# Four column quarters, three in one PSUM bank, and a last row in three pieces, at the end of an 8-core expert layer

**Profile.** How to read it: one execution, slowest core, us unless ns; L and a number is a source line. 1 busy time by engine, 2 the same in 40 slices (tenths; PEclk the granted TensorE clock), 3 DMA queues, 4 the chain that set the end, 5 groups by cost and what they waited for, 6 DMA issues and landing times.

```text
span 435.5 us, 4060 instructions; the slowest of 8 cores (431.3 to 435.5 us)
## 1 busy us (share of the span) xinstructions
PE 266.5 (61%) x1720; PEld 115.6 (27%) x1720; DVE 138.9 (32%) x264; ACT 51.2 (12%) x134; POOL 34.3 (8%) x40
## 2 busy tenths in 40 slices
PE   3999999999788899765852406333233323332265
PEld 1344444444245554131320201111011100111033
DVE  4523000000732300030360398234432443334453
ACT  1531000000403200000100021000000000000001
POOL 1000000000000000000032004111111011113000
PEclk9999999999969658966675658555555555555558
DMA  8999999999999999999999999999999999999980
GB/s 234 329 336 349 335 345 340 331 340 343 344 339 335 334 344 330 345 347 342 348 330 329 345 348 348 334 348 351 342 348 342 348 342 339 346 351 343 342 287 32
DMA packets 16225, 143.50 MB, mean 330 GB/s; under 512 B 1820, under 2 KB 2204, under 8 KB 4032
## 3 DMA queue, kind: packets, MB, share of 16 engines
q1 hardware_dynamic: 10832, 75.77, 51.2%
q0 software_dynamic: 5040, 67.11, 44.5%
q10 hardware_dynamic: 336, 0.37, 0.4%
HBM read 142.99 MB, written 0.26 MB: 329 GB/s over the span
## 4 chain that ended last, share of the span: by engine, by line
DMA 45%; PE 39%; DVE 9%; SPq 4%; ACT 1%; issue 1%; DVEq 0%; ACTq 0%
DMA ring<-in_peer_uv,rows 31%; DMA ring<-in_w_pq 10%; PE psum L416 7%; PE psum L408 7%; SPq L324 4%; PE psum L375 4%; DMA ring<-in_w_wo 3%; DVE ring L1126 3%; PE psum L398 3%; PE psum L575 3%; PE psum L693 2%; PE psum L459 2%; PE psum L433 2%; PE psum L699 1%; DMA square<-in_rows 1%
## 5 line engine op out<-in xcount | busy, mean ns | idle before, releaser
L693 PE MATMUL psum<-ring,hT 128*32 128x256 f32 x496 | 56.5, 602 | 117.9 <-ACT hT L830 117.9
L1126 DVE SCALAR_TENSOR_TENSOR ring<-ring,psum 128x2048 f32<-128x2048 f32 x32 | 72.9, 2287 | 94.7 <-DMA ring<-in_peer_uv,rows 92.6
L693 PEld LDWEIGHTS psum<-ring,hT 128*32 128x32 f32 x496 | 17.7, 152 | 156.3 <-ACT hT L830 142.8
L338 POOL DMA_INDIRECT ring<-in_peer_uv,rows x30 | 28.2, 942 | 346.4 <-DVE rows L1105 218.8
L642 PE MATMUL psum<-ring,qpT 128*32 128x256 f32 x256 | 25.4, 545 | 24.0 <-DMA ring<-in_w_pq 23.4
L416 PE MATMUL psum<-ring,hT 128*128 128x512 f32 x64 | 34.9, 626 | 0.0
L408 PE MATMUL psum<-ring,hT 128*64 128x512 f32 x128 | 30.2, 615 | 0.0
L826 ACT ACTIVATE acted<-dot 128x1 f32<-128x1 f32 x32 | 6.5, 203 | 153.3 <-DVE ring L1126 153.3
L969 DVE COPY qp<-psum 128x512 f32<-128x512 f32 x1 | 0.7, 694 | 70.2 <-PE psum L433 70.2
L375 PE MATMUL psum<-square,ckv 36*128 36x512 f32 (+1 forms) x18 | 15.3, 1044 | 7.3 <-DMA square<-in_rows 7.3
L642 PEld LDWEIGHTS psum<-ring,qpT 128*32 128x32 f32 x256 | 9.3, 144 | 39.0 <-DMA ring<-in_w_pq 31.1
(11 more groups left out here) (200 smaller groups left out, 245.1 us busy)
## 6 DMA issues: line engine op xcount, KB each, us to landing
ring<-in_w_ch SPq DMA_DIRECT2D x16, 1024.0 KB, 22.9
ring<-in_w_wo SPq DMA_DIRECT2D x16, 1024.0 KB, 26.8
ring<-in_w_pq SPq DMA_DIRECT2D x16, 1024.0 KB, 32.2
ring<-in_w_b SPq DMA_DIRECT2D x8, 1024.0 KB, 20.6
ring<-in_w_kvq SPq DMA_DIRECT2D x8, 960.0 KB, 20.7
ring<-in_w_uq SPq DMA_DIRECT2D x3, 768.0 KB, 17.1
ring<-in_x_all SPq DMA_DIRECT2D x2, 1024.0 KB, 8.7
ring<-in_w_uk SPq DMA_DIRECT2D x2, 1024.0 KB, 14.6
```

The costliest lines, as they stand in the source:

```text
L338: pool.indirect_dma_start(o, None, table, bass.IndirectOffsetOnAxis(ap=index, axis=0)).then_inc(done, 16)
L693: last = mm(ps[h][rows_of(j), 0:HALF_W], mixing[:, g, :], v_part(g)[:, j, h], start=False, stop=False)
L1126: nc.vector.scalar_tensor_tensor(out=slot("u", g), in0=slot("u", g), scalar=1.0, in1=h1_rows, op0=ALU.mult, op1=ALU.mult, accum_out=dot[:, ...
```

**Old kernel.**

| | before |
|---|---|
| time, median of 3 runs | 436.58 us (435.78 to 453.24) |
| profiled execution: its own time | 437.29 us |
| profiled execution: span of the slowest core (core 7) | 435.5 us |
| spans of the 8 cores | 431.3 to 435.5 us |
| busy share of TensorE / VectorE / ScalarE | 61% / 32% / 12% |
| HBM traffic | 143.5 MB, mean 330 GB/s |
| share of the chain that ended last: DMA / TensorE / VectorE | 45% / 39% / 9% |

**Computes.**

```python
idx = i1 * N_KEYS + i2                      # 8 heads x 16 experts for each token
g = jax.nn.softmax(best_s, axis=-1)
u = expert_u[idx]
a = jax.nn.gelu(jnp.einsum('thkd,td->thk', u, xb).astype(jnp.float32), approximate=False)
w = (g * a).astype(xb.dtype)
return jnp.einsum('thk,thkd->td', w, expert_v[idx])
...
h = layer_norm(DEEPNORM_ALPHA * h + f, ln2_g[layer], ln2_b[layer])
```

**Change tried.** The columns of v are laid out in four quarters of 128 columns (per head group j) and not in two halves. The output's 512 columns lie side by side in PSUM from column 128 on: 384 of them in bank 0, 128 in bank 1. Tile 31's v arrives as a half row and two quarter rows, each with its own semaphore, so its matmuls are 4 of 256 columns and twice 4 of 128. bn_stats runs over 384 and 128 columns. The matmuls that nobody reads are 6 in place of 10. VectorE computes one index column more.

```diff
@@ -63,8 +63,9 @@
 RING = 15
 PAIRS = RING // 2
 BN = 6
-HALF_W = W // 2
-WARM_MATMULS = 10
+QUARTER_W = W // 4
+MOST_W = W - QUARTER_W
+WARM_MATMULS = 6
 
 
 class Columns:
@@ -180,7 +181,7 @@
         best, bi = sb("best", [P, TOPK]), sb("bi", [P, TOPK], U32)
         bhl, bhlf = sb("bhl", [P, 2, TOPK], U32), sb("bhlf", [P, 2, TOPK])
         key = sb("key", [P, 2, TOPK])
-        row_f, rows, late_rows = sb("row_f", [P, TOPK]), sb("rows", [P, TILES], U32), sb("late_rows", [P, 5], U32)
+        row_f, rows, late_rows = sb("row_f", [P, TOPK]), sb("rows", [P, TILES], U32), sb("late_rows", [P, 6], U32)
         gate, gsum = sb("gate", [P, TOPK]), sb("gsum", [P, 4])
         dot, acted = sb("dot", [P, TILES]), sb("acted", [P, TILES])
 
@@ -214,13 +215,16 @@
         ps = [psum[:, b * 512:(b + 1) * 512] for b in range(8)]
         h1_rows = psum[:, 4 * 512:8 * 512]
 
+        out_rows = psum[:, QUARTER_W:QUARTER_W + W]
+        out_most, out_rest = out_rows[:, 0:MOST_W], out_rows[:, MOST_W:W]
+
         ident, same_token = EARLY.cut(early, "ident"), EARLY.cut(early, "same_token")
 
 
         landed = [sem(f"landed{s}") for s in range(RING)]
         gathered = [sem(f"gathered{s}") for s in range(PAIRS)]
         late_u_landed = [sem(f"late_u{g}_landed") for g in LATE]
-        next_to_last_v_landed, last_v_landed = sem("next_to_last_v_landed"), [sem(f"last_v{h}_landed") for h in range(2)]
+        next_to_last_v_landed, last_v_landed = sem("next_to_last_v_landed"), [sem(f"last_v{h}_landed") for h in range(3)]
         early_loaded, rows_loaded, middle_loaded = sem("early_loaded"), sem("rows_loaded"), sem("middle_loaded")
         blocks_made, rows_spread, rows_copied = sem("blocks_made"), sem("rows_spread"), sem("rows_copied")
 
@@ -257,7 +261,7 @@
         best_shifted, gate_exped, rows_ready, gated = (sem("best_shifted"), sem("gate_exped"), sem("rows_ready"),
                                                        sem("gated"))
         gelu_done, mixing_ready = sem("gelu_done"), sem("mixing_ready")
-        first_half_done = sem("first_half_done")
+        most_done = sem("most_done")
         out_ready, stored = sem("out_ready"), sem("stored")
 
         def pair(g):
@@ -345,13 +349,15 @@
 
             half_rows = peer_uv.rearrange("e (h n) -> (e h) n", h=2)
             quarter_rows = peer_uv.rearrange("e (h n) -> (e h) n", h=4)
+            eighth_rows = peer_uv.rearrange("e (h n) -> (e h) n", h=8)
             for i, g in enumerate(LATE):
                 wait_pair_free(pool, g)
                 gather(slot("u", g), half_rows, late_rows[:, i:i + 1], late_u_landed[i])
             gather(slot("v", LATE[0]), half_rows, late_rows[:, 2:3], next_to_last_v_landed)
+            gather(slot("v", LATE[1])[:, 0:D // 2], quarter_rows, late_rows[:, 3:4], last_v_landed[0])
             for h in range(2):
-                gather(slot("v", LATE[1])[:, h * D // 2:(h + 1) * D // 2], quarter_rows, late_rows[:, 3 + h:4 + h],
-                       last_v_landed[h])
+                lo = (2 + h) * D // 4
+                gather(slot("v", LATE[1])[:, lo:lo + D // 4], eighth_rows, late_rows[:, 4 + h:5 + h], last_v_landed[1 + h])
 
         @block.tensor
         def _(pe):
@@ -677,10 +683,11 @@
             score_keys(1)
 
 
-            for h in range(2):
-                mm(ps[h][:, 0:HALF_W], ident, h1_alpha[:, h * HALF_W:(h + 1) * HALF_W], start=True, stop=False)
-            def v_part(g):
-                return slot("v", g).rearrange("p (h j n) -> p j h n", h=2, j=J)
+            mm(out_most, ident, h1_alpha[:, 0:MOST_W], start=True, stop=False)
+            mm(out_rest, ident, h1_alpha[:, MOST_W:W], start=True, stop=False)
+
+            def v_part(g, j, lo, n):
+                return slot("v", g).rearrange("p (q j n) -> p j q n", q=4, j=J)[:, j, lo:lo + n]
 
             for g in range(TILES - 1):
                 pe.wait_ge(mixing_ready, g + 1)
@@ -688,26 +695,29 @@
                     pe.wait_ge(next_to_last_v_landed, 16)
                 else:
                     wait_gathered(pe, g)
-                for h in range(2):
-                    for j in range(J):
-                        last = mm(ps[h][rows_of(j), 0:HALF_W], mixing[:, g, :], v_part(g)[:, j, h],
-                                  start=False, stop=False)
+                for j in range(J):
+                    mm(out_most[rows_of(j), :], mixing[:, g, :], v_part(g, j, 0, 3), start=False, stop=False)
+                for j in range(J):
+                    last = mm(out_rest[rows_of(j), :], mixing[:, g, :], v_part(g, j, 3, 1), start=False, stop=False)
                 last.then_inc(used["v"], 1)
                 if g == LATE[0] - 1:
 
                     for n in range(WARM_MATMULS):
-                        mm(ps[2][:, 0:HALF_W], ident, h1_alpha[:, 0:HALF_W], start=True, stop=True)
+                        mm(ps[2][:, 0:W // 2], ident, h1_alpha[:, 0:W // 2], start=True, stop=True)
 
 
             g = TILES - 1
             pe.wait_ge(mixing_ready, g + 1)
             pe.wait_ge(last_v_landed[0], 16)
             for j in range(J):
-                last = mm(ps[0][rows_of(j), 0:HALF_W], mixing[:, g, :], v_part(g)[:, j, 0], start=False, stop=True)
-            last.then_inc(first_half_done, 1)
+                mm(out_most[rows_of(j), 0:W // 2], mixing[:, g, :], v_part(g, j, 0, 2), start=False, stop=False)
             pe.wait_ge(last_v_landed[1], 16)
             for j in range(J):
-                last = mm(ps[1][rows_of(j), 0:HALF_W], mixing[:, g, :], v_part(g)[:, j, 1], start=False, stop=True)
+                last = mm(out_most[rows_of(j), W // 2:], mixing[:, g, :], v_part(g, j, 2, 1), start=False, stop=True)
+            last.then_inc(most_done, 1)
+            pe.wait_ge(last_v_landed[2], 16)
+            for j in range(J):
+                last = mm(out_rest[rows_of(j), :], mixing[:, g, :], v_part(g, j, 3, 1), start=False, stop=True)
             last.then_inc(used["v"], 1)
 
             fold_stats(3, 2, J * 2 * BN)
@@ -870,10 +880,7 @@
                 nc.vector.bn_aggr(mv[:, 3, :], ps[bank][:, 0:J * width]).then_inc(var_ready, 1)
                 dve.wait_ge(var_ready, 3 + count)
                 cuts = [slice(n * W // pieces, (n + 1) * W // pieces) for n in range(pieces)]
-                centred, gain = resid, g
-                if pieces > 1:
-                    centred, gain = (a.rearrange("p (h n) -> p h n", h=pieces) for a in (resid, g))
-                step(nc.vector.scalar_tensor_tensor(out=centred, in0=src, scalar=mv[:, 3, 0:1], in1=gain,
+                step(nc.vector.scalar_tensor_tensor(out=resid, in0=src, scalar=mv[:, 3, 0:1], in1=g,
                                                     op0=ALU.subtract, op1=ALU.mult))
                 rooted_next()
                 link(nc.vector.reciprocal(rstd[:, :], std[:, 3:4]))
@@ -1098,9 +1105,11 @@
                     step(nc.vector.tensor_scalar(late_rows[:, 0:2], row_f[:, TOPK - 2:TOPK], 2.0, None, ALU.mult))
                     step(nc.vector.tensor_scalar(late_rows[:, 2:3], row_f[:, TOPK - 2:TOPK - 1], 2.0, 1.0,
                                                  ALU.mult, ALU.add))
+                    step(nc.vector.tensor_scalar(late_rows[:, 3:4], row_f[:, TOPK - 1:TOPK], 4.0, 2.0,
+                                                 ALU.mult, ALU.add))
                     for h in range(2):
-                        step(nc.vector.tensor_scalar(late_rows[:, 3 + h:4 + h], row_f[:, TOPK - 1:TOPK],
-                                                     4.0, float(2 + h), ALU.mult, ALU.add))
+                        step(nc.vector.tensor_scalar(late_rows[:, 4 + h:5 + h], row_f[:, TOPK - 1:TOPK],
+                                                     8.0, float(6 + h), ALU.mult, ALU.add))
                     settle()
                 nc.vector.tensor_copy(rows[:, batch * TOPK:(batch + 1) * TOPK], row_f[:, :]).then_inc(rows_ready, 1)
 
@@ -1128,13 +1137,13 @@
                                                ).then_inc(used["u"], 1)
 
 
-            dve.wait_ge(first_half_done, 1)
-            step(nc.vector.bn_stats(own_stats[:, 0:BN], ps[0][:, 0:HALF_W]))
+            dve.wait_ge(most_done, 1)
+            step(nc.vector.bn_stats(own_stats[:, 0:BN], out_most))
             dve.wait_ge(used["v"], TILES)
-            link(nc.vector.bn_stats(own_stats[:, BN:2 * BN], ps[1][:, 0:HALF_W]))
+            link(nc.vector.bn_stats(own_stats[:, BN:2 * BN], out_rest))
             spread_own(2 * BN)
-            block_norm(resid, psum[:, 0:2 * 512].rearrange("p (h n) -> p h n", h=2)[:, :, 0:HALF_W],
-                       ROWS.cut(rows_sb, "ln2_g"), ROWS.cut(rows_sb, "ln2_b"), 3, 2, out_ready, 2 * BN, pieces=2)
+            block_norm(resid, out_rows, ROWS.cut(rows_sb, "ln2_g"), ROWS.cut(rows_sb, "ln2_b"), 3, 2, out_ready, 2 * BN,
+                       pieces=2)
 
 
 def kernel(**inputs):
@@ -1178,8 +1187,8 @@
         "ln1_g": a["ln1_g"][0], "ln1_b": a["ln1_b"][0], "ln2_g": a["ln2_g"][0], "ln2_b": a["ln2_b"][0],
```

(4 more changed lines are left out.)

**Estimate beforehand.** Gathers bound the kernel until tile 29, then TensorE sets the end. 1.6 us gained there, less 0 to 0.15 us for statistics and 0.1 us for packets, makes about 1.4 us: 435.1 us, between 433.5 and 436.9.

**Effect.** Change in run time: -0.22%.

| | before | changed |
|---|---|---|
| median of 22 runs each | 437.92 us | 435.82 us (434.77 to 436.64) |
| ratio, 95% interval | | 0.9978 (0.9967 to 0.9988) |
| profiled execution: its own time | 437.29 us | 436.26 us |
| its span, slowest core | 435.5 us (core 7) | 434.5 us (core 1) |
| chain that ended last: DMA / TensorE / VectorE | 45% / 39% / 9% | 42% / 40% / 8% |

The change makes the kernel 0.22% faster, which is 0.96 us of 436.66 (0.5 to 1.4 us by the interval).

A forecast was written before the change was run, and what follows sets the result against it.

The forecast's parts named there:

- The unread matmuls end 2.0 us earlier: On TensorE before tile 30: 8 of 20 unread instructions go, the other 12 end near 426.0 us, behind the clock's rise.
- The last piece of v caps the gain: At tile 31: one DMA engine of 16 runs on at 25 GB/s, landing the last piece of v near 428.0 us.
- TensorE ends at 428.3 in place of 429.9, 1.6 us earlier: End of tile 31: only 128 columns of matmul, about 0.25 us, wait for the last piece; 1.6 us gained.
- The statistics lose 0 to 0.15 us: At the end: statistics over 384 columns take 0.55 to 0.65 us, not 0.44, and may still run; 0 to 0.15 lost.
- Smaller packets cost 0.1 us: In the last gathers of v: smaller packets may cost 0.1 us.
- The sum: Over the kernel's end: the gain less the losses is about 1.4 us, giving a predicted 435.1 us.
- The way to the other side: Slowest core: clock at half until tile 31, last 40 matmul instructions 1.5 to 2 us longer, end about 437.3 us.

The follow-up runs named there:

- the second profile of the changed kernel: Changed kernel, unaltered, run again beside the kernel before on the chip of the other experiments: 441.99 us median, ratio 0.9981 (0.9968 to 0.9993).
- the three kernels with two pieces on that chip: Kernel before again (442.97 us), kernel before with 6 unread matmuls (442.90 us), changed kernel with tile 31's second half in one gather (442.86 us).

**Why the prediction was right in its direction and too large.**

The main cause of the gain is the shorter row of matmuls that nobody reads. In the kernel before they kept TensorE until 428.00 us on the slowest core. The data for tile 30 had landed by then, the last traffic for tile 31 was just ending, and two tiles of matmuls were still to come. The chain that ended last ran through these unread matmuls on 7 of 8 cores. With 6 of them in place of 10 it goes back to the last gather on all 8 cores. Putting the 10 back into the changed kernel, and changing nothing else, brought the chain back through them on 7 of 8 cores. The time from the start of VectorE's product for tile 29 to the end of a core (called the distance below; the mean of the 8 cores) rose from 17.76 to 18.70 us. The kernel then took 1.0013 times the time before (0.9995 to 1.0031), where the changed kernel took 0.9981 (0.9968 to 0.9993) on the same chip. So without the shorter row there is no gain. That the shorter row makes the gain by itself isn't shown by the times: the kernel before with 6 unread matmuls took 1.0005 times its time (0.9973 to 1.0037), though its distance was 17.91 us against 18.19 and 18.53.

- **The unread matmuls end 2.0 us earlier.** Right: they ended 1.90 us earlier in the mean (10.96 to 9.06 us behind tile 29's product), and the clock rose to full before tile 30 as forecast. The granted clock is 1.00 when tile 30 starts. The Trainium skill ("TensorE: Matmul & The Clock Gate", Part 1: The HAM clock gate) gives the two levels as 1.2 and 2.4 GHz and the engine's sustained work as what brings the upper one. The trace agrees: without the unread matmuls tile 30 started at a clock of 0.50.
- **The last piece of v caps the gain.** Right in kind: a DMA share of one engine in 16 goes on to the end, and the last quarter row now ends every core's wait. The Trainium skill ("DMA: Bandwidth & Descriptors", "Why a DMA increments its semaphore by 16 and not by 1") says that only the full count means that all data have landed, so the slowest engine sets the moment. The windows agree: with 15 engines' worth of share gone (0.06 and 0.07 left), TensorE still waits. Which engine it is, these traces don't tell.
- **TensorE ends at 428.3 in place of 429.9, 1.6 us earlier: the step that failed.** The forecast took the end of the last traffic, near 428.0 us, for the moment when TensorE may go on, and gave the last 128 columns about 0.25 us. The traffic did end near 428.0 on the slowest core of the changed kernel. But the last matmuls started at 428.55, 0.55 us behind it, and took 0.43 us, so TensorE ended at 428.98. Counted from tile 29's product that is 0.96 us earlier than on the slowest core before (13.21 to 12.25). The term was also sized on core 7 alone, whose unread matmuls ended latest of the 8 cores (11.35 us behind tile 29's product against a mean of 10.96). In the mean TensorE ended only 0.29 us earlier (12.85 to 12.56), since the last quarter's matmuls started at 12.13 us (11.82 in the second profile of the changed kernel) and not at the 11.35 of the forecast. The time shows 0.96 us in all, not the 1.4 forecast (0.5 to 1.4 by the interval).
- **The statistics lose 0 to 0.15 us.** Wrong in sign. The size of the long one was right (0.57 us for 384 columns, forecast 0.55 to 0.65), but it runs while the last quarter is awaited and multiplied, and only the short one (0.30 us, before 0.43) stands behind it. Statistics ended 0.37 us behind TensorE in place of 0.50. They lose (0.61 us) only where nothing is awaited, as with the split and 10 unread matmuls.
- **Smaller packets cost 0.1 us.** It was about 0.04 us: the second half row took 1.14 to 1.20 us behind the first in two gathers, 1.10 to 1.14 us in one.
- **The sum.** 1.6 less 0 to 0.15 less 0.1 is about 1.4, which from 436.58 us gives 435.2; the forecast 435.1 stands 0.1 lower.
- **The way to the other side**, a clock that stays at half with 12 instructions of unread matmuls, didn't come: with them the last tiles ran at full clock. A half clock came with none: 18.45 us of distance (cores 4 to 7), 0.69 us longer than with 6 on the same chip (17.76). The price that the forecast named for it, 1.5 to 2 us of matmul time, was right: tiles 30 and 31 took TensorE 3.64 us on a core at half clock throughout (core 6), against 1.94 us at full clock with nothing awaited. Most of it is hidden, since at full clock TensorE waits for the last landing anyway.

So the two parts depend on each other. The split of tile 31's v into three pieces brings nothing as long as the queue is late (with 10 unread matmuls a distance of 18.70 us against 18.19 and 18.53 of the kernel before). Once the end waits for data, the split takes 0.31 us of work from behind the last landing: from the last released matmuls to the core's end it is 6.25 us with 6 unread matmuls and two halves (17.91 less 11.66) and 5.94 us in the changed kernel on the same chip (17.76 less 11.82).

What stays open: whether the last piece also lands later when the row comes in three. Its matmuls started at 11.82 us against 11.66 and 11.63 with two pieces, the cores of one profile scattering by 1.5 us. The last window of 0.05 us with traffic ended at 11.31 us in the mean against 11.14 to 11.19 in the three kernels with two pieces on that chip, and at 11.61 against 11.23 in the first pair of profiles. Open too is how much of the 0.96 us belongs to each part, since the times of the parts alone don't stand apart from 1. And it is open why the mean core's end shortened by only 0.43 to 0.49 us while the time fell by 0.84 to 0.96 us. In the first pair of profiles the slowest core gained 1.08 us. The two cores with the earliest tile 29 in the changed kernel gained nothing (18.88 and 18.56 us, 18.86 and 18.63 before), which fits, but it wasn't tried.

**What to carry to other kernels.**

Matmuls that only keep the clock up stand in the same queue as the real ones: count them so that the clock is up and they end before the next data land, and check that on every core and not on one. Cut the last transfer finer, and keep the shortest work behind the last piece, only when the engine waits for that piece; before that the cut is worth nothing. Size such a gain against the next limiter's own time, measured on all cores, and for a load that is the start of the work that waits for it and not the end of its traffic (here about 0.5 us apart).

**What the runs showed of the hardware.**

The last v row is finished by a single DMA engine's worth of traffic (share 0.06 at 25 GB/s, 0.07 at 29 GB/s). A half row of the tile is 128 x 4,096 bytes, 32,768 for each of 16 engines if spread evenly, so 1.1 to 1.3 us at these rates, an estimate from those windows. The second half followed the first by 1.10 to 1.14 us wherever both were awaited, and the second of two quarters by 1.14 to 1.20 us.

Between the last window of 0.05 us with traffic and the start of the matmuls that wait for it lie 0.45 to 0.55 us: on all 8 cores of the changed kernel's first profile, of the kernel before with 6 unread matmuls, and of the changed kernel with its second half in one gather. On core 1 of the changed kernel it is 428.00 to 428.55. In the changed kernel's second profile it is 0.40 to 0.55 us.

A group of 4 matmuls (8 instructions) of 128 columns costs 0.22 us from start to start when nothing is awaited (437.15 to 437.37), half of the 0.43 us of 256 columns (436.72 to 437.15): at full clock the quarter cut has no price on TensorE.
